# Toeplitz bias tables written from SBUF with a broadcast source, in place of a row store and a copy inside the memory

## What was changed

The two row scratches in device memory are gone, and with them the store of the rows and the wait for it. Each table is now written by one transfer whose source is the row tile in SBUF, broadcast 128 times; the order of its axes becomes head, repeat, position (each head has 128 rows of 384 values one behind the other), where it was repeat, head, position. The reads follow the new layout: partition stride 383 elements instead of heads * 384 - 1. The loads of `tri` and `cmask` are issued after the wait for the tables instead of ahead of it.

```diff
-        row1 = nc.dram_tensor("toe1_rows", (A_H, TOE), F32, kind="Internal").ap()
-        row2 = nc.dram_tensor("toe2_rows", (N_H, TOE), F32, kind="Internal").ap()
-        toe1 = nc.dram_tensor("toe1_scratch", (P, A_H * TOE), F32, kind="Internal").ap()
-        toe2 = nc.dram_tensor("toe2_scratch", (P, N_H * TOE), F32, kind="Internal").ap()
+        toe1 = nc.dram_tensor("toe1_scratch", (A_H, P, TOE), F32, kind="Internal").ap()
+        toe2 = nc.dram_tensor("toe2_scratch", (N_H, P, TOE), F32, kind="Internal").ap()
...
             e.wait_ge(toe_out, 2)
 
 
-            for rows, row in ((row1, tsum[0]), (row2, tsum[1])):
-                e.dma_start(rows, row).then_inc(toe_rows, 16)
+            for table, row, heads in ((toe1, tsum[0], A_H), (toe2, tsum[1], N_H)):
+                e.dma_start(table, row.unsqueeze(1).to_broadcast([heads, P, TOE])).then_inc(toe_dma, 16)
+            e.wait_ge(toe_dma, 32)
             load(e, "tri", tri[:], t_in["tri"])
             load(e, "cmask", cmask[:], t_in["cmask"])
-            e.wait_ge(toe_rows, 32)
-            for table, rows, heads in ((toe1, row1, A_H), (toe2, row2, N_H)):
-                every = bass.AP(tensor=rows.tensor, offset=0, ap=[[0, P], [1, heads * TOE]])
-                e.dma_start(table, every).then_inc(toe_dma, 16)
-            e.wait_ge(toe_dma, 32)
         pool_steps.append(toe_pool)
...
             for h in range(heads):
                 for c0, w, off in ((0, P, 255), (P, S, 127)):
-                    src = bass.AP(tensor=table.tensor, offset=h * TOE + off, ap=[[heads * TOE - 1, P], [1, w]])
+                    src = bass.AP(tensor=table.tensor, offset=h * P * TOE + off, ap=[[TOE - 1, P], [1, w]])
                     e.dma_start(dst(h)[:, c0:c0 + w], src).then_inc(landed[name], 16)
```

More of the change, by code:

```diff
@@ L765, in build @@
         rows0 = p1[:, :, 0:D]
-        toe_mm, toe_rows, toe_out, toe_dma = sem("toe_mm"), sem("toe_rows"), sem("toe_out"), sem("toe_dma")
+        toe_mm, toe_row, toe_out, toe_dma = sem("toe_mm"), sem("toe_row"), sem("toe_out"), sem("toe_dma")
         tt1f = tt1[:].rearrange("p a b -> p (a b)")
```

## The computation

```python
    bias = rel_table[t5_bucket(np.clip(step, 0, span) * dilation)]
    bias = jnp.transpose(bias, (2, 0, 1)).astype(jnp.float32)
    logits = jnp.einsum('bhrnid,bhrnjd->bhrnij', qb, kb,
                        preferred_element_type=jnp.float32) * HEAD_DIM ** -0.5
    logits = jnp.where(valid, logits + bias[None, :, None, None], -jnp.inf)
...
        s_w = jnp.einsum('btgjd,bsgd->bgjts', qb, kwb) * scale + rel_bias_grid(rel_table, dist_w)
        p_w = masked_softmax(s_w, valid_w)
```

## Where the time went without the edit

| | before |
|---|---|
| median of 3 executions | 3460.66 us |
| range | 3454.99 to 3461.07 us |
| the profiled execution | 3454.99 us, span 3453.2 us |
| granted clock over the span | 0.925 |
| TensorE matmuls busy | 3079.0 us, 89% |
| VectorE busy | 1596.2 us, 46% |
| ScalarE busy | 1312.0 us, 38% |
| GpSimd busy | 47.7 us, 1% |
| weight queue (q1), share of 16 DMA engines | 39.1% |
| GpSimd's queue (q0), share of 16 DMA engines | 2.6%, 5744 packets, 32.31 MB |
| chain that ended last, share of TensorE | 83% |

### Its profile

One profiled execution on the slowest core, in us unless ns is written; L12 is line 12 of the kernel. 1 busy time (PEld: TensorE's weight loads), 2 busy tenths in 40 slices (PEclk: granted clock), 3 DMA queues, 4 the chain that ended last, 5 costly groups with the idle time before them and its releaser, 6 DMA issues.

```text
span 3453.2 us, 36207 instructions
## 1 busy us (share of the span) xinstructions
PE 3079.0 (89%) x14022; PEld 2529.9 (73%) x14022; DVE 1596.2 (46%) x1648; ACT 1312.0 (38%) x1404; POOL 47.7 (1%) x91
## 2 busy tenths in 40 slices
PE   6998765988999999997997888899889999999997
PEld 5876545766887778776885676678768787888785
DVE  3433345545554455544424556444355444444443
ACT  3323332444443344434334335422233444334432
POOL 0001000000000000000001000000000000000000
PEclk9988666999999999998988898898999999999998
DMA  6533111433554555444525333222445455555552
GB/s 239 194 122 101 61 68 61 168 137 114 188 185 152 182 189 182 150 170 180 194 84 194 110 112 133 98 98 80 160 158 183 171 183 182 183 188 188 177 189 109
DMA packets 77124, 519.32 MB, mean 150 GB/s; under 512 B 9576, under 2 KB 9808, under 8 KB 23232
## 3 DMA queue, kind: packets, MB, share of 16 engines
q1 hardware_dynamic: 71280, 485.64, 39.1%
q0 software_dynamic: 5744, 32.31, 2.6%
HBM read 509.49 MB, written 12.35 MB: 151 GB/s over the span
## 4 chain that ended last, share of the span: by engine, by line
PE 83%; DVE 6%; ACT 5%; DMA 2%; issue 2%; DVEq 1%; ACTq 1%; SPq 0%; POOL 0%; POOLq 0%; PEldq 0%
PE acc L271 24%; PE acc L273 23%; PE acc L272 23%; DVE w_lo L190 2%; ACT w_hi L185 1%; PE wk L604 1%; PE wk L635 1%; ACT h_hi L430 1%; PE wk L1212 1%; PE wk L1118 1%; PE wk L1787 1%; PE wk L618 1%; PE wk L1785 1%; PE wk L607 1%; PE wk L1778 1%
## 5 line engine op out<-in xcount | busy, mean ns | idle before, releaser
L190 DVE TENSOR_TENSOR w_lo<-w_raw,w_hi 128x2048 fp32r<-128x2048 f32 (+2 forms) x492 | 1060.4, 2157 | 1245.7 <-ACT w_hi L185 1245.4
L185 ACT ACTIVATE w_hi<-w_raw 128x2048 fp32r<-128x2048 f32 (+2 forms) x492 | 888.0, 1806 | 1228.5 <-PE acc L273 1188.2
L271 PE MATMUL acc<-w_hi,h_hi 128*128 128x512 f32 x2656 | 1075.6, 405 | 102.6 <-DVE w_lo L190 46.2
L272 PE MATMUL acc<-w_lo,h_hi 128*128 128x512 f32 x2656 | 1058.8, 399 | 0.0
L273 PE MATMUL acc<-w_hi,h_lo 128*128 128x512 f32 x2656 | 1057.0, 398 | 0.0
L271 PEld LDWEIGHTS acc<-w_hi,h_hi 128*128 128x128 f32 x2656 | 517.5, 195 | 227.6 <-issue 64.2
L273 PEld LDWEIGHTS acc<-w_hi,h_lo 128*128 128x128 f32 x2656 | 515.9, 194 | 110.7
L272 PEld LDWEIGHTS acc<-w_lo,h_hi 128*128 128x128 f32 x2656 | 518.1, 195 | 104.8
L271 PE MATMUL acc<-w_hi,f_hi 128*128 128x512 f32 x856 | 342.0, 400 | 14.9 <-DVE x L319 7.0
L273 PE MATMUL acc<-w_hi,f_lo 128*128 128x512 f32 x856 | 338.6, 396 | 0.0
L272 PE MATMUL acc<-w_lo,f_hi 128*128 128x512 f32 x856 | 337.1, 394 | 0.0
(11 more groups left out here) (360 smaller groups left out, 2185.6 us busy)
## 6 DMA issues: line engine op xcount, KB each, us to landing
w_raw<-in_w_up_a SPq DMA_DIRECT2D x76, 1024.0 KB, 4.8
w_raw<-in_w_up_b SPq DMA_DIRECT2D x72, 1024.0 KB, 4.8
w_raw<-in_w_win SPq DMA_DIRECT2D x52, 1024.0 KB, 4.8
w_raw<-in_w_merge SPq DMA_DIRECT2D x32, 1024.0 KB, 4.8
w_raw<-in_w_down_a SPq DMA_DIRECT2D x32, 1024.0 KB, 4.8
w_raw<-in_w_down_b SPq DMA_DIRECT2D x32, 1024.0 KB, 4.8
w_raw<-in_w_win2g SPq DMA_DIRECT2D x24, 1024.0 KB, 4.9
w_raw<-in_w_down_a SPq DMA_DIRECT2D x24, 768.0 KB, 4.1
```

Source lines behind the costliest of these rows:

```text
L185: act_.activation(w_hi[:, s % SPL, 0:k], w_raw[:, s % RAW, 0:k], ACT.Copy).then_inc(hi_ready, 1)
L190: dve_.tensor_tensor(w_lo[:, s % SPL, 0:k], w_raw[:, s % RAW, 0:k], w_hi[:, s % SPL, 0:k].bitcast(F32), ALU.subtract).then_inc(lo_ready, 1)
L271: pe_.matmul(o, xh, wh, start=kt == 0, stop=False)
L272: pe_.matmul(o, xh, wl, start=False, stop=False)
```

## Timing with the edit

The kernel now needs 0.91% more time.

| | before | after |
|---|---|---|
| median | 3460.79 us (4 runs) | 3492.05 us (4 runs) |
| range | 3454.99 to 3461.07 us | 3488.51 to 3501.97 us |
| span of the profiled execution | 3453.2 us | 3489.6 us |

The change makes the kernel slower: ratio 1.0091, 95% interval 1.008 to 1.0103, some 31 us by the medians, so small but clear of the noise. The forecast was 3460 us, 3453 to 3467.

A forecast was written before the change was run, and what follows sets the result against it. The prediction took TensorE to bound the kernel where the change acts, with the GpSimd queue's transfers off the path that sets the end. Its terms summed to 0 us, giving 3460 us, between 3453 and 3467.

The forecast's parts named there:

- TensorE bounds the kernel there: In the early weight products, TensorE is busy without a gap from 60 us on; ScalarE waits for it, not for transfers.
- The new writes take 13 to 25 us: On the GpSimd queue, the two added 3.75 MB table transfers take 13 to 25 us, ending at about 70 to 82 us.
- The queue of GpSimd has over 130 us to spare: Loads behind the wait, issued from 78.27 us, are first used at 214.0 us, so nothing there sets the end.
- The second layout changes only addresses: At the bias reads, the new layout costs nothing: loads issued over 12.67 us from 283 are first used at 368.1 us.
- What remains is contention: From 60 to 80 us the DMA share is 0.96 to 1.06, and TensorE doesn't stop even there.
- Sum: 0 us: Over the whole kernel, the change was to add or save 0 us; same time had chance 0.87.
- The strongest way to a slower end: Slow one-partition reads or few DMA engines make weight loads miss their 5.4 us turn: about 3480 us; slower had 0.08.

## Review

### Why the prediction was wrong, point by point

The cause of the measured slowdown, some 31 us, is this: the broadcast write reads its rows out of 12 and 8 neighbouring SBUF partitions, one table each, and such a source gave 72 GB/s with both tables under way and 50 GB/s with the second alone. The DMA engines were thus kept busy by it for 73 us instead of 20, and the weight loads, which run on the same engines, got too few turns. The ring of four buffers, into which the weights are loaded in items of 1 MB ahead of their use, ran dry, and TensorE stood for 29.7 us and then ran part of its work at a lower clock, which cost some 4.7 us more. With the rows taken from another tile in SBUF, 12 and 8 neighbouring partitions gave 3491.19 us, and the same number of partitions 9 apart gave 3455.19 us; the kernel before had 3459.47 and 3456.28 us beside them.

- **TensorE bounds the kernel there, and ScalarE, which splits the weights, waits for TensorE and not for a transfer.** Right for the kernel before. But it says only that the weight loads had room then; it is no bound on what they can lose. After the change ScalarE waited 44.4 us for weight loads, 29.4 us of it at a stretch.
- **The new writes take 13 to 25 us.** Wrong, and this is the step that failed. They landed 41.0 and 73.7 us after their issue, and the queue waited 72.86 us. The price was taken from the 24 bias reads, 3072 pieces of 0.5 and 1 KB in some 18 us. Those go from memory into 128 partitions, and nothing in them shows what a read out of 12 or 8 partitions costs. The price was carried over by the number and size of the pieces, and these were not what counted: with 1.5 KB pieces, the same bytes and the same layout, a source in memory landed in 15.9 and 30.6 us, and an SBUF source over all 128 partitions in 12.4 and 17.6 us.
- **The queue of GpSimd has over 130 us to spare.** Right in kind. After the change the weights that it loads for the next stage were issued at 132.27 us instead of 78.27 and were first used at 250.9 us, so no engine waited for them.
- **The second layout changes only addresses.** Right. The 24 bias reads took 12.68 us to issue against 12.67, and with the rows copied from memory again, the new layout kept, the kernel took 3456.32 us against 3456.28.
- **What remains is contention, and TensorE doesn't stop even with the DMA share near 1. Sum: 0 us.** Wrong, by way of the failed price. In the kernel before, a share near 1 from 60 to 80 us went with 394 and 386 GB/s: the copies inside the memory moved much per unit of time, and were over in 20 us. After, a share of 0.95 went with 74 GB/s. A share says how long the engines are held, not what they deliver. From 60 to 70 us the weights' queue moved 0.11 MB, where it had moved 1.26 MB before; from 57 to 97 us it moved 2.56 MB, 64 GB/s, while TensorE uses one item of 1 MB per 5.44 us, some 190 GB/s.
- **The strongest way to a slower end: reads out of one partition are slow, or sit on few DMA engines, weight loads miss their turn, and the clock falls after the gaps; about 3480 us.** Its second half came true, the missed turns and the lower clock; a slower end had 0.08 in all. Neither of its two reasons did. The same number of partitions 9 apart lost nothing, so a single partition isn't that slow. And with both tables under way the writes took 93.9% of the time of all 16 engines, so they didn't sit on few. What made the reads slow is that the partitions are neighbours. The time was 12 us too low: TensorE waited 29.7 us, and the matmuls behind the waits took some 4.7 us more, with the granted clock at 0.50, one half of the full 2.4 GHz, from 90 to 110 us, when TensorE had stood.

What of it hangs on the Trainium skill: its page "SBUF — State Buffer", section "Door 1: The DMA port swizzle", says that four neighbouring partitions lie on one of 16 DMA ports, and gives about 27 GB/s per port. By that rule, as an estimate, rows on partitions 0 to 11 reach 3 ports and at most 82 GB/s, rows on 0 to 7 reach 2 ports and at most 54 GB/s. The traces agree from just below, with 72 and 50 GB/s; and with a step of 9, where the rule puts every row of a table on a port of its own, the transfers moved 197 GB/s. The runs show that neighbourhood is what counts; that they share a port by fours is that page's statement, and no run here tells it from a group of another size.

The loss isn't in proportion to the bytes. With only the 12-head table written from SBUF (60% of the bytes) the slow write took 36.8 us, TensorE waited 4.5 us more than before, and the kernel took 3461.69 us against 3456.28. A rough rule gives both in size: while the slow write runs, the weights supply about 0.07 MB per us, so TensorE falls behind by 0.62 us per us, and the items that lie ready cover some 16 us of that. For 72.86 us, the case that the rate was read from, that makes 29 us, measured 29.7; for 36.8 us it makes 7 us, measured 4.5 us of waits and some 6 us in the time. The second case doesn't confirm the rule: in it the weights' queue moved 0.10 MB per us beside the slow write, not 0.07, and by that rate the rule gives 1 to 2 us. Nor does a run measure the 16 us by themselves (three items of 5.44 us are 16.3 us). What is shown is that a slow write half as long cost about a fifth, which fits that what lies ready hides its first part.

### What to carry to other kernels

Price a transfer by its own two ends: from how many SBUF partitions, and how far apart, it reads or writes, and take the price from a row of the trace with the same ends, not from one with the same piece size. A transfer that nobody waits for can still set the end if it holds the shared DMA engines with little to show for it; compare its time with what the prefetched items cover (here TensorE ran for 25 us on four items after its loads had fallen behind) and look at GB/s beside the DMA share. If a few rows must be broadcast, spread them over partitions, or copy from memory. (The spread source was tried with other values in the rows; what it costs to bring the bias rows to such partitions wasn't measured.)

### What the runs showed of the hardware that was not expected

- Broadcasting rows from SBUF: 12 and 8 neighbouring partitions gave 72 GB/s with both tables under way, and the 8 alone 50 GB/s; the same number of partitions 9 apart gave 197 GB/s with both tables under way.
- A packet of 4.6 KB from neighbouring partitions held a DMA engine for 0.96 us, one of 4.1 KB from partitions 9 apart for 0.661 * 160 us / 475 = 0.22 us, while the other queue's packets weren't longer themselves (0.025 * 160 us / 13 = 0.31 us after, 0.415 * 160 us / 170 = 0.39 us before). From 60 to 70 us there were 13 packets of the weights where there had been 170: they lost turns, not speed.
- A copy whose own source lay in memory took 55.3 us beside the slow write and 30.6 us without it; why isn't shown.
